# A decoder step on eight cores: sample rounds with a block more between their steps, and the recurrence's output ahead of the end states

## What was changed

The third scoring comes a block later in the i unit and the fourth behind it; the second weighing goes from ahead of the i unit's second half to behind its first block; the third weighing goes from the end of that half to between the two q halves, and the fourth behind the turned latents. The pages of the last two rounds swap homes to suit, and the order of the first weight loads with them. In the head loop the recurrence's output products and the sum of its squares come a step earlier, and the products and VectorE steps of the end states come behind them.

```diff
-_first = [12, 0, 1, 3, 4, 2, 5, 6, 7, 11, 8, 10, 14, 13]
-_later = [12, 0, 9, *_first[2:]]
+_first = [0, 1, 12, 3, 4, 2, 5, 6, 7, 11, 8, 10, 14, 13]
+_later = [*_first[:2], 9, *_first[2:]]
...
-             ("s3", 2), ("z", 0), ("z", 1), ("a", 0), ("a", 1), ("a", 2), ("s4", 0), ("s4", 1),
-             ("x3", 0), ("w", 0), ("w", 1), ("w", 2), ("mix", 0), ("t", 0), ("t", 1), ("s3", 0)]
+             ("s3", 2), ("z", 0), ("z", 1), ("s4", 0), ("s4", 1), ("s4", 2), ("a", 0), ("a", 1),
+             ("a", 2), ("x3", 0), ("w", 0), ("w", 1), ("w", 2), ("mix", 0), ("t", 0), ("t", 1)]
...
-        LAST_READ = {12: (("sv_mm", 3),), 3: (("sv_mm", 4),), ...
+        LAST_READ = {12: (("sv_mm", 4),), 3: (("sv_mm", 4),), ...
         FIRST_USE = {N_OUT - 2: (("sv_mm", 3),), ...
...
             pool.wait_ge(*step("sv_mm", 1))
+            load_pages("s4", 3)
             load_pages("a", 3)
-            load_pages("s4", 2)
             load_pages("x3", 1)
...
-            pool.wait_ge(*step("sv_mm", 2))
-            load_pages("s3", 1)
...
-                if t == 6:
+                if t == 5:
                     act.wait_ge(*step("o_summed", 1))
...
-                if t == 5:
+                if t == 4:
                     act.wait_ge(*step("ot_mm", 1))
...
             i_block(0)
+            i_block(1)
             round_max(2)
             lows(10)
-            i_block(1)
             i_block(2)
             i_block(3)
             round_max(3)
...
+            dve.wait_ge(*step("sv_mm", 3))
             i_block(4)
...
-                if t == 5:
-                    dve.wait_ge(*step("s_old_loaded", 16))
-                    dve.wait_ge(*step("state_kept", 1))
...
-                            dve.scalar_tensor_tensor(s_new[:, h, k, :], old[:, h, :], ...
+                if t == 6:
+                    dve.wait_ge(*step("o_factor", 1))
+                    dve.scalar_tensor_tensor(flat, bank[5][:, 0:BH * W], const("g_out", 1), flat, ...).then_inc(S("o_normed"), 1)
                 if t == 7:
-                    dve.wait_ge(*step("o_factor", 1))
-                    dve.scalar_tensor_tensor(flat, o, const("g_out", 1), flat, ...).then_inc(S("o_normed"), 1)
...
                 if t == 4:
                     lows(14)
+                if t == 5:
+                    dve.wait_ge(*step("s_old_loaded", 16))
+                    dve.wait_ge(*step("state_kept", 1))
...
+                            dve.scalar_tensor_tensor(s_new[:, h, k, :], old[:, h, :], ...
...
                 if r:
                     wait("sx_exp", r)
+                    wait("spt_kept", r)
...
-            weighed(1)
             unit(TU0["i"] + 1, i_outs, h_hi, h_lo, False, True, each="i_block",
-                 between={0: lambda: scored(2), 2: lambda: probs_turned(2), 3: lambda: weighed_and_scored(2)})
+                 between={0: lambda: weighed(1), 1: lambda: scored(2), 3: lambda: probs_turned(2)})
+            scored(3)
...
             gate_half("q", 1, 0)
+            weighed(2)
+            gate_half("q", 1, 1)
             probs_turned(3)
-            gate_half("q", 1, 1)
-            weighed(3)
-            wait("top_step", 1)
-            turned(bank[0][0:1, 0:P], top_max, ident).then_inc(S("top_turned"), 1)
...
+            weighed(3)
+            wait("top_step", 1)
+            turned(bank[0][0:1, 0:P], top_max, ident).then_inc(S("top_turned"), 1)
             gate_half("g", 4, 0)
...
                 if t == 4:
-                    end_products()
+                    output_products()
                 if t == 5:
-                    output_products()
+                    gate_products()
+                    end_products()
                 if t == 6:
-                    gate_products()
+                    sample_products()
```

More of the change, by code:

```diff
@@ L243 @@
         ("xw_turned", 2), ("squares_summed", 1), ("cq_turned", 1), ("q_mm", 2), ("rows_turned", 1), ("lat_mm", 1), ("lat_turned", 1), ("own_turned", 1), ("self_score", 1),
-        ("top_turned", 1), ("kv_turned", CC), ("pe_turned", 1), ("top_spread", 1), ("decay_mm", BLOCKS), ("span_mm", BH), ("keys_first", 1), ("latent_mm", 1), ("q_turned", 2),
-        ("keys_rest", HEADS // 2 - 1), ("kd_mm", 1), ("values_mm", BLOCKS), ("qk_turned", 2), ("state_mm", 1), ("att_mm", 1), ("end_mm", 2), ("ot_mm", 1), ("o_summed", 1),
+        ("kv_turned", CC), ("pe_turned", 1), ("top_turned", 1), ("top_spread", 1), ("decay_mm", BLOCKS), ("span_mm", BH), ("keys_first", 1), ("latent_mm", 1), ("q_turned", 2),
+        ("keys_rest", HEADS // 2 - 1), ("kd_mm", 1), ("values_mm", BLOCKS), ("qk_turned", 2), ("state_mm", 1), ("att_mm", 1), ("ot_mm", 1), ("o_summed", 1), ("end_mm", 2),
         ("sample_mm", 1), ("g_turned", 1), ("sample_turned", 1)),
@@ L256 @@
          ("keys_decayed", BLOCKS), ("lat_t_kept", 1), ("q_t_kept", 2), ("odd_kept", HEADS // 2), ("v_kept", BLOCKS), ("decay_kept", 1), ("qe_ready", 2), ("ke_ready", NCH),
-        ("att_kept", NCH), ("state_step", 2 * BH), ("sample_kept", 1), ("o_normed", 1), ("o_gated", 1)),
+        ("att_kept", NCH), ("state_step", 2 * BH), ("o_normed", 1), ("sample_kept", 1), ("o_gated", 1)),
 }
@@ L750, in build @@
             RESIDUAL[FFN_NORM[no] + 1] = (0.5, (("down_half", no), ("unit_used", UNITS_OF[f"down{no}"][-1] + 1)))
-        LAST_READ = {12: (("sv_mm", 3),), 3: (("sv_mm", 4),), 5: (("kv_stored", 32), ("values_mm", BLOCKS)), 6: (("values_mm", BLOCKS),), 7: (("values_mm", BLOCKS),),
+        LAST_READ = {12: (("sv_mm", 4),), 3: (("sv_mm", 4),), 5: (("kv_stored", 32), ("values_mm", BLOCKS)), 6: (("values_mm", BLOCKS),), 7: (("values_mm", BLOCKS),),
                      11: (("state_mm", 1),), 8: (("sample_mm", 1),), 10: (("g_turned", 1),), 14: (("sample_turned", 1),), 13: (("mix_lo_done", 2),), 9: (("unit_used", N_OUT + 3),)}
@@ L1634, in _ @@
                                           ALU.mult).then_inc(S("att_kept"), 1)
-                if t == 5:
-                    dve.wait_ge(*step("s_old_loaded", 16))
-                    dve.wait_ge(*step("state_kept", 1))
[L1638 to L1643, removed]
+                flat = o_fac[:].rearrange("p h t -> p (h t)")
+                if t == 6:
+                    dve.wait_ge(*step("o_factor", 1))
+                    dve.scalar_tensor_tensor(flat, bank[5][:, 0:BH * W], const("g_out", 1), flat, op0=ALU.mult, op1=ALU.mult).then_inc(S("o_normed"), 1)
                 if t == 7:
-                    dve.wait_ge(*step("o_factor", 1))
-                    o, flat, out = bank[5][:, 0:BH * W], o_fac[:].rearrange("p h t -> p (h t)"), o_b[:].rearrange("p h t -> p (h t)")
-                    dve.scalar_tensor_tensor(flat, o, const("g_out", 1), flat, op0=ALU.mult, op1=ALU.mult).then_inc(S("o_normed"), 1)
                     dve.wait_ge(*step("o_normed", 1))
                     dve.wait_ge(*step("g_t_kept", 1))
-                    dve.tensor_tensor(out, flat, g_t[:].rearrange("p h t -> p (h t)"), ALU.mult).then_inc(S("o_gated"), 1)
+                    dve.tensor_tensor(o_b[:].rearrange("p h t -> p (h t)"), flat, g_t[:].rearrange("p h t -> p (h t)"), ALU.mult).then_inc(S("o_gated"), 1)
                 if t < HEADS:
@@ L1670, in _ @@
                     lows(14)
+                if t == 5:
+                    dve.wait_ge(*step("s_old_loaded", 16))
+                    dve.wait_ge(*step("state_kept", 1))
+                    for h in range(BH):
+                        dve.wait_ge(*step("end_mm", h // 2 + 1))
+                        for k, old in enumerate((state, s_old)):
+                            at = h % 2 * 2 * P + k * P
+                            dve.scalar_tensor_tensor(s_new[:, h, k, :], old[:, h, :], decay[:, h, k:k + 1], bank[6 + h // 2][:, at:at + P], op0=ALU.mult, op1=ALU.add) \
+                                .then_inc(S("state_step"), 1)
                 if t == 6:
@@ L2237, in gate_products, with sample_products @@
                 mm(bank[4][:, 0:BH * W], ones, o_b[:].rearrange("p h t -> p (h t)"), start=True, stop=True).then_inc(S("o_summed"), 1)
+            def sample_products():
                 wait("lat_t_kept", 1)
```

## What the kernel has to compute

```python
# layer 0's mixer; every row also goes through half_ffn before and behind it, then layer 1 (gated conv, half_ffn)
c_q, c_kv, k_pe, q_b, f_b, i_b, g_b = split(h @ w_in)
# sample rows: attention over 4096 cached latent rows, 32 pages of 128 rows, found by the page table
sc_past = q_lat @ ckv_past.T + q_pe @ kpe_past.T          # times SM_SCALE
p = softmax(concat([sc_past, sc_self]))
o_lat = p[:, :n_past] @ ckv_past + p[:, n_past:] @ ckv     # then through w_uv
# prompt rows: causal attention, 8 heads, 512 keys
# recurrence (HGRN2), 4 heads of 128:
o_c = qe_c @ S;  S = dec_c * S + kd_c.T @ v_c              # end state S is an output too
o = o * rsqrt(mean(o*o) + eps) * g_out * silu(g_raw)
y = concat([o_a, o_b]) @ w_out
```

## The kernel as it stood

| what | value |
|---|---|
| time, three runs | 906.74, 908.6, 923.9 us; median 908.6 |
| the profiled execution's own time | 907.56 us |
| its span, slowest core (core 1) | 906.0 us |
| spans of cores 0 to 7 | 903.8, 906.0, 901.6, 904.4, 901.0, 900.3, 900.1, 899.3 us |
| busy, core 1 | TensorE 867.8, VectorE 677.4, ScalarE 515.6 us |
| core 1, 450 to 480 us | TensorE busy 25.15 us, granted clock 0.89, DMA share 0.51 |
| core 1, 510 to 540 us | TensorE busy 30.00 us, granted clock 1.00, DMA share 0.50 |
| core 1, 540 to 600 us | TensorE busy 55.81 us, granted clock 0.97, DMA share 0.94 |
| core 1, 600 to 700 us | TensorE busy 100.00 us, granted clock 1.00, DMA share 1.00 |
| core 5, 450 to 480 us | TensorE busy 29.67 us, granted clock 1.00, DMA share 0.67 |

### Profiler output for the unedited kernel

How to read it: one execution, slowest core, us unless ns; L and a number is a source line. 1 busy time by engine, 2 the same in 40 slices (tenths; PEclk the granted TensorE clock), 3 DMA queues, 4 the chain that set the end, 5 groups by cost and what they waited for, 6 DMA issues and landing times.

```text
span 906.0 us, 15900 instructions; the slowest of 8 cores (899.3 to 906.0 us)
## 1 busy us (share of the span) xinstructions
PE 867.8 (96%) x5694; PEld 692.2 (76%) x5694; DVE 677.4 (75%) x794; ACT 515.6 (57%) x620; POOL 60.2 (7%) x64
## 2 busy tenths in 40 slices
PE   5999999999999999999989998999999999989996
PEld 5999999999999999986756775567666766546673
DVE  5789996446999866557424765988889898979894
ACT  6655553213555434445313765877797778768773
POOL 0000000000000000252330420000000000100000
PEclk9999999999999999999989999999999999999999
DMA  8413232532223283296356669999999999999991
GB/s 245 141 48 118 94 100 83 140 100 69 96 95 114 62 225 119 96 272 208 119 163 205 200 210 303 336 343 344 336 327 345 342 336 329 344 341 333 333 340 54
DMA packets 34975, 190.41 MB, mean 210 GB/s; under 512 B 4626, under 2 KB 4684, under 8 KB 18386
## 3 DMA queue, kind: packets, MB, share of 16 engines
q1 hardware_dynamic: 24594, 125.77, 42.8%
q10 hardware_dynamic: 6624, 48.24, 16.0%
q0 software_dynamic: 3680, 15.38, 5.7%
HBM read 188.02 MB, written 0.89 MB: 209 GB/s over the span
## 4 chain that ended last, share of the span: by engine, by line
PE 85%; issue 5%; DVE 5%; ACT 2%; DMA 2%; DVEq 0%; SPq 0%; ACTq 0%
PE banks L707 14%; PE banks L708 14%; PE banks L709 14%; PE banks L1888 6%; PE banks L1890 6%; PE banks L1889 6%; PE banks L525 6%; PE banks L527 6%; PE banks L526 6%; DVE sb_t_lo L674 2%; DMA sb_x<-in_x 1%; PE banks L2071 1%; DMA sb_t_raw<-in_w_t 1%; PE banks L2291 1%; ACT sb_t_hi L659 1%
## 5 line engine op out<-in xcount | busy, mean ns | idle before, releaser
L674 DVE TENSOR_TENSOR sb_t_lo<-sb_t_raw,sb_t_hi 128x2048 fp32r<-128x2048 f32 (+2 forms) x131 | 291.9, 2254 | 22.5 <-ACT sb_t_hi L659 22.2
L659 ACT ACTIVATE sb_t_hi<-sb_t_raw 128x2048 fp32r<-128x2048 f32 (+2 forms) x131 | 245.7, 1888 | 63.8 <-PE banks L709 43.8
L707 PE MATMUL banks<-sb_t_hi,sb_x_hi 128*67 128x512 f32 (+1 forms) x336 | 127.4, 379 | 3.8 <-DVE sb_t_lo L674 3.0
L708 PE MATMUL banks<-sb_t_lo,sb_x_hi 128*67 128x512 f32 (+1 forms) x336 | 126.8, 377 | 0.0
L709 PE MATMUL banks<-sb_t_hi,sb_x_lo 128*67 128x512 f32 (+1 forms) x336 | 126.7, 377 | 0.0
L527 PE MATMUL banks<-sb_a_hi,sb_w_lo 128*128 128x258 f32 x352 | 99.8, 283 | 0.0
L525 PE MATMUL banks<-sb_a_hi,sb_w_hi 128*128 128x258 f32 x352 | 99.5, 283 | 0.2 <-DVE sb_a_lo L1341 0.2
L526 PE MATMUL banks<-sb_a_lo,sb_w_hi 128*128 128x258 f32 x352 | 99.4, 282 | 0.0
L1888 PE MATMUL banks<-sb_sum_hi,sb_w_hi 128*128 128x258 f32 x288 | 82.2, 285 | 3.8 <-DVE sb_gate L1357 2.1
L1889 PE MATMUL banks<-sb_sum_lo,sb_w_hi 128*128 128x258 f32 x288 | 81.4, 283 | 0.0
L1890 PE MATMUL banks<-sb_sum_hi,sb_w_lo 128*128 128x258 f32 x288 | 81.4, 282 | 0.0
(11 more groups left out here) (420 smaller groups left out, 1867.7 us busy)
## 6 DMA issues: line engine op xcount, KB each, us to landing
sb_t_raw<-in_w_t SPq DMA_DIRECT2D x81, 1024.0 KB, 19.1
sb_t_raw<-in_w_t ACTq DMA_DIRECT2D x46, 1024.0 KB, 23.2
sb_w_raw<-in_w_group SPq DMA_DIRECT2D x36, 512.0 KB, 3.7
sb_raw<-in_w SPq DMA_DIRECT2D x16, 384.0 KB, 3.2
sb_raw<-in_w SPq DMA_DIRECT2D x16, 320.0 KB, 4.6
sb_raw<-in_w SPq DMA_DIRECT2D x8, 512.0 KB, 6.9
sb_x<-in_x SPq DMA_DIRECT2D x4, 516.0 KB, 10.4
sb_t_raw<-in_w_t SPq DMA_DIRECT2D x2, 768.0 KB, 7.1
```

Of the source, the lines that this page charges most:

```text
L659: nc.scalar.activation(t_hi[HI_SLOT[n]][:, first:chunks * width], t_raw[RAW_SLOT[n]][:, first:chunks * width], ACT.Copy).then_inc(S("unit_ ...
L674: nc.vector.tensor_tensor(t_lo[RAW_SLOT[n]][:, first:chunks * width], t_raw[RAW_SLOT[n]][:, first:chunks * width], t_hi[HI_SLOT[n]][:, fir ...
L707: nc.tensor.matmul(out, token_hi(k), wh, start=first and i == 0, stop=False)
L708: nc.tensor.matmul(out, token_hi(k), wl, start=False, stop=False)
```

## Expected

TensorE was taken as the bound, only just, at the two changed places, with the weight stream filling the DMA engines behind 545 us. Removed -6.6 us, new wait about 4.4 us: sum -2.2 us, 906.5 us, range 901 to 911.

## On the chip

The edit cost 0.92% of the run time.

The changed kernel takes 918.13 us (median of 19 runs, lowest 914.23) against 909.07 us for the kernel before it on the same chips (19 runs, lowest 906.31). The ratio is 1.0092, 95% interval 1.0071 to 1.0112: some 8 us slower. The forecast was 906.5 us, range 901 to 911.

The account below looks back on a forecast made before the run.

Parts of the forecast that it names:

- a larger gain: Waits and clock dip removed in the sample rounds and head loop, together -6.6 us.
- A new wait of about 4.4 us for the first gate unit's weights: Behind the i unit: weights ready 16.1 us later, TensorE has work for 11.7, so a new wait of about 4.4 us.
- The old wait of 4.4 us at the second weighing: Second weighing's wait for round 1's turned probabilities: a block of twelve products stands between, 1.6 us of 4.4 stays.
- The clock: Dip of the granted clock behind the second weighing's old wait, 0.11 of 30 us or 3.3 us, should go.
- The spans of cores 5 and 7: Spans of 900 us, little old wait (1.3 us or less); they get the new wait in full and close up.
- The head loop wins its 0.5 us wait: In the head loop, the 0.5 us wait for the squares goes.
- the 2.0 us wait for the split mix: Head loop: this 2.0 us wait stays, as its ScalarE step stands behind the last head's scaling anyway.
- The strongest way to the other side: New wait drops the clock, and ScalarE's in-order wait for a q unit stops round 2's turning: 912 us; no chance given.

## Review

### Why the prediction was wrong

The main cause of the slowdown is the place of the third round's weighing (the products of the turned probabilities with the pages). It reads the last pages that share memory with the weight slot of the first unit of the gate projection g, so its end releases that unit's 1 MB load, which ScalarE then splits into a high part and TensorE multiplies. The change puts it behind the last block of the i unit, a scoring and a q half, some 8 us later. The weights come late, ScalarE stands 9.30 us for them ahead of copying the fourth round's turned probabilities, TensorE waits 4.8 us, and the granted clock falls to half behind the wait. With this one step moved in the kernel before, the kernel took 917.49 us (ratio 1.0072, 1.0037 to 1.0107), close to the 918.13 us of the whole change; with it brought forward again in the changed kernel, to right behind the i unit, 913.65 us (1.0028, 0.9991 to 1.0064).

The prediction knew of this wait and set a larger gain against it (908.6 less 2.2 is 906.4, written as 906.5). That gain failed to come on the cores that set the time, and the half clock behind the new wait was not counted. Point by point:

- *A new wait of about 4.4 us for the first gate unit's weights.* Right in cause and size: 4.8 us. The load took 6.9 us to reach ScalarE instead of the 5.7 that was assumed. The prediction had it at the first g half; it sits a step earlier, at the fourth weighing, since ScalarE splits the weights ahead of its copy. With the two turned round the wait went to the g half, 6.2 us on core 1, and the time stayed (917.08 us).
- *The old wait of 4.4 us at the second weighing shrinks to 1.6 us and its 3.3 us of half clock go: -6.1 us.* This is the step that failed. The wait was read as that of a short chain (turn, copy, weigh) that a block of matmuls would cover. TensorE did wait for ScalarE's copy, but the copy was late for a reason outside that chain: on core 1 of the kernel before the probabilities were turned at 452.7, ScalarE was free at 454.4, and it copied at 459.66. With the sample rounds' part of the change alone, core 1, the slowest, still waited 3.2 us at that weighing, in three pieces; TensorE was busy 21.34 of the 25 us from 450 to 475 (before: 20.15), and its granted clock there was 0.86 as before. So about 1.2 us of the 6.1 were won. On cores 0, 2 and 3 of the same execution TensorE won 1.3 to 1.6 us, and the clock, 0.93 before on cores 0 and 3, stayed at 1.00; so the added distance helps, but by much less than the sum had. With the third weighing put back as well, core 7's plain matmuls inside a unit stood up to 1.59 us apart, waiting for nothing that the profile shows, while ScalarE stood 10.71 us; matmuls put ahead of the weighing can't cover a stretch in which matmuls themselves stand. In each trace the cores that stand like this belong to one half of the chip: cores 0 to 3 in the kernel before and on one of the two chips used afterwards, cores 4 to 7 on the other, and cores 6 and 7 in the changed kernel's own profile. Core 1 was free of it there, core 7 was not (3.1 us in three pieces, and the new 4.8 us).
- *The clock.* Even as a saving, 3.3 us was too much: 0.11 of 30 us counts time in which TensorE stood anyway. On core 1 the clock was at half from 458.4 to 465.0 us, and TensorE's work began at 460.2, so its work lost about 2.4 us (an estimate, half of that time). The new wait on core 1 of the changed kernel costs about 2.6 us in the same way (half clock to 494.9 us, work from 489.75), for which the sum had nothing.
- *The spans of cores 5 and 7 grow by the new wait and close up to the others.* With the rounds' part alone they were 906.5 and 909.2 us instead of 900.3 and 899.3. But the others did not stay where they were, as the sum had it: core 1 went from 906.0 to 916.0, since it kept most of the old wait and got the new one. That is the slowest core, and so the time.
- *The head loop wins its 0.5 us wait, and the 2.0 us wait for the split mix stays.* On core 1 the 0.5 us went and the 2.0 us stayed. What the prediction did not see is the clock: it can fall behind the 24 short output products, and the end states' products, moved behind them, then take 3.62 instead of 1.94 us. In the profile of the changed kernel this is nearly all that core 1 lost: 5.7 of 6.4 us between the start of the loop and the output projection. The head loop's part alone measured 910.11 us, ratio 1.0016 (0.9978 to 1.0054), so its share of the loss is not shown; on single cores it costs about 5 us.
- *The strongest way to the other side: the new wait drops the clock as the old one did, and the turning of round 2 is held up too, 912 us.* The clock did drop, 0.89 in 480 to 510 us on core 1; the turning was not held up (TensorE busy 30.00 of 30 us up to 480). The drop was the likely case, not the outlying one: the old waits of 4.4 and 4.6 us on cores 1 and 3, and the new ones of 4.8 and 5.0 us there, all had half clock behind them. And 912 us was still too low, as it kept the gain at the old wait.

The Trainium skill, "TensorE: Matmul & The Clock Gate" (Part 1: The HAM clock gate), says that the throttled state is the default and that activity releases it. At the new wait the trace agrees, with matmuls of 0.60 us right behind the 4.8 us and 0.39 us ahead of it; in the head loop of the changed kernel the clock fell although the profile shows TensorE busy 2.00 of every 2 us.

Open is what holds the engines at 450 to 465 us. It coincides with GpSimd's page loads, twelve or thirteen in a row, and with the DMA engines' page queue busy: on the stalled core 1 of the kernel before its packets took 80.9% and 88.0% of the 16 engines in 446 to 450 and 450 to 454 us, on the free core 5 48.0% and 73.1%. But free cores issue the same loads. The Trainium skill, "Runtime: NRT & Kernel Launch" (Instruction fetch mechanics), says that each sequencer fetches its next block of instructions through a DMA queue of its own while it runs the current one; by that, such a block could be late behind the page packets. The trace does not decide it: core 5 had an instruction packet in 458 to 462 us and core 1 none from 446 to 470, but the stalled core 0 and the free cores 4 and 7 all had theirs in 462 to 466. No run here tested it. Open too are whether the rounds' part with the third weighing put back costs 0.3% or nothing, and how much the head loop adds on the cores that set the time.

### What to carry to other kernels

Before moving a step later, look up what its end releases: here a weighing was moved for TensorE's sake, and it held the key to a memory slot whose load took 6.9 us, so 8 us of delay used up slack that no view of TensorE's waits shows. When the profile puts a wait down to "issue" or "remote", ask when its inputs were ready: here one engine was late for no cause in the profile, and a block of work between the two steps won 1.2 of the expected 6.1 us on the slowest core. Count the clock for waits that appear just as for those that go. And read the cores that set the time: here the traced core 1 had lost its old wait, while the slow cores kept it.

### What the runs showed of the hardware

- Engines of some cores can stand for microseconds with their inputs ready. In the kernel with the third weighing put back and the old head loop, core 7 had TensorE gaps of 0.42 to 1.59 us between matmuls while ScalarE stood for 10.71 us with the turned probabilities ready at 452.9 us; VectorE had started its maximum some 4.5 us late just before. GpSimd issued thirteen indirect page loads meanwhile. Cores 0 to 3 of the same execution issued them too and did not stand.
- The granted clock can fall to half with TensorE busy by the profile all the time: on core 1 of the changed kernel TensorE was busy 2.00 of every 2 us from 525 to 551, and the clock was 0.50 from 537 to 549 us, behind 24 output products of at most 67 columns. It need not: on core 1 of the kernel before it stayed at 1.00 behind the same products.
- From the end of the step that releases it to ScalarE's first use, a 1 MB weight load took 5.7 us in the kernel before, 6.9 us in the changed kernel and 7.2 us with the one weighing moved (core 1 each time).
